# Latents as three products of 192 columns into one result, evacuated by one operation

### What does this kernel compute?

```python
# BATCH 1, SEQ 1024, CTX_LEN 256, D_MODEL 1024, KV_LORA 128, QK_ROPE 64, float32
h = rms_norm(x, norm_g) * (1.0 + scale) + shift          # likewise for the context tokens
u, g_pool, q_a, kv_a, g_mla, m_pool, m_mla = split_in(h @ w_in)
c_kv, k_rope = kv_a[..., :128], kv_a[..., 128:192]
kv = rms_norm(c_kv, kv_norm_g) @ w_kvb                    # per head: 128 key and 128 value columns
# softmax over all latent and context keys, scores = q_nope.k_nope + q_rope.rope(k_rope)
```

### What was edited?

Per feature tile, the product of xTH with high and low weights side by side (384 columns) and that of xTL with the high weights (192 columns) become three products of 192 columns, all summed into the same 192 columns of PSUM. The result then leaves by one scaling, in place of a scaling and a scaled addition of the second half.

```diff
@@ VectorE
             def latents_of(t):
                 dve.wait_ge(w_ps, W_AT["kv", t] + 1)
                 ps = bank(("kv", t))
-                settle(ts(kv[:, t, :], ps[:, 0:KVW], rstd[:, t:t + 1], None, ALU.mult))
-                stt(out=kv[:, t, :], in0=ps[:, KVW:2 * KVW], scalar=rstd[:, t:t + 1], in1=kv[:, t, :], op0=ALU.mult,
-                    op1=ALU.add).then_inc(w_free, 1)
+                ts(kv[:, t, :], ps[:, 0:KVW], rstd[:, t:t + 1], None, ALU.mult).then_inc(w_free, 1)
@@ TensorE
                     b, f = (2 * t + kt // 4) % XB, slice(kt % 4 * P, (kt % 4 + 1) * P)
-                    mm(ps[:, 0:2 * KVW], xTH[:, b, f], w[:, kt].rearrange("p a n -> p (a n)"), start=(kt == 0),
-                       stop=False)
-                    last = mm(ps[:, 0:KVW], xTL[:, b, f], w[:, kt, 0, :], start=False, stop=(kt == KT - 1))
+                    last = mm3(nc, ps[:, 0:KVW], xTH[:, b, f], xTL[:, b, f], w[:, kt, 0, :], w[:, kt, 1, :], kt == 0,
+                               kt == KT - 1)
```

### What does the profiler show before the change?

How to read it: one execution, slowest core, us unless ns; L and a number is a source line. 1 busy time by engine, 2 the same in 40 slices (tenths; PEclk the granted TensorE clock), 3 DMA queues, 4 the chain that set the end, 5 groups by cost and what they waited for, 6 DMA issues and landing times.

```text
span 340.2 us, 5141 instructions; the slowest of 8 cores (334.0 to 340.2 us)
## 1 busy us (share of the span) xinstructions
PE 315.0 (93%) x2004; PEld 273.0 (80%) x2004; DVE 227.3 (67%) x318; ACT 197.9 (58%) x272; POOL 151.3 (44%) x122
## 2 busy tenths in 40 slices
PE   8889899878997989999999999999999979899992
PEld 8766899668976978789888898898897869787781
DVE  1537577689999536965654647546449578878985
ACT  3734477673556948465747656745554635665543
POOL 2000640065799356453254425505523398077700
PEclk9979999977999999999999999999999979999997
DMA  7998977764688489764772763673662869573911
GB/s 165 314 320 246 318 276 289 248 228 175 177 273 240 133 262 319 280 220 142 153 268 107 247 171 121 233 248 132 204 190 77 286 245 255 220 241 132 308 64 62
DMA packets 11768, 73.04 MB, mean 215 GB/s; under 512 B 1568, under 2 KB 1696, under 8 KB 3552
## 3 DMA queue, kind: packets, MB, share of 16 engines
q1 hardware_dynamic: 11600, 72.18, 65.6%
q0 software_dynamic: 144, 0.52, 0.5%
HBM read 72.18 MB, written 0.52 MB: 214 GB/s over the span
## 4 chain that ended last, share of the span: by engine, by line
PE 66%; DVE 12%; DMA 7%; ACT 6%; POOL 4%; issue 4%; SPq 0%; DVEq 0%; ACTq 0%
PE psW L263 8%; PE psW L265 8%; PE psW L264 8%; PE psT L1407 6%; POOL wlo L592 4%; PE psW L1485 4%; DMA win<-in_win 4%; ACT whi L713 3%; DVE wlo L592 2%; DMA wraw<-in_stream 2%; PE psT L1623 2%; PE psS L1679 2%; PE psS L1678 2%; PE psS L1677 2%; PE psS L1680 2%
## 5 line engine op out<-in xcount | busy, mean ns | idle before, releaser
L592 POOL TENSOR_TENSOR wlo<-wraw,whi 128x512 fp32r<-128x512 f32 x90 | 127.6, 1450 | 136.0 <-ACT whi L713 136.0
L713 ACT ACTIVATE whi<-wraw 128x2048 fp32r<-128x2048 f32 x41 | 78.2, 1916 | 10.7 <-DMA wraw<-in_stream 8.8
L592 DVE TENSOR_TENSOR wlo<-wraw,whi 128x2048 fp32r<-128x2048 f32 (+1 forms) x19 | 45.3, 2389 | 24.3 <-ACT whi L713 24.3
L991 DVE TENSOR_TENSOR ptL<-psT,ptH 128x512 fp32r<-128x512 f32 (+1 forms) x48 | 27.2, 594 | 22.4 <-ACT ptH L713 22.4
L263 PE MATMUL psW<-whi,hTH 128*128 128x512 f32 (+1 forms) x88 | 36.3, 413 | 5.4 <-POOL wlo L592 5.1
L713 ACT ACTIVATE ptH<-psT 128x512 fp32r<-128x512 f32 (+1 forms) x48 | 23.5, 526 | 21.8 <-PE psT L1407 21.8
L265 PE MATMUL psW<-whi,hTL 128*128 128x512 f32 (+1 forms) x88 | 34.9, 397 | 0.0
L264 PE MATMUL psW<-wlo,hTH 128*128 128x512 f32 (+1 forms) x88 | 34.7, 394 | 0.0
L1225 DVE TENSOR_REDUCE nmax<-psS 128x1 f32<-128x1280 f32 x16 | 23.8, 1489 | 13.0 <-PE psS L1680 13.0
L887 ACT ACTIVATE E<-psS,nmax 128x1280 f32<-128x1280 f32 x16 | 21.3, 1332 | 12.7 <-DVE nmax L1225 12.6
L263 PEld LDWEIGHTS psW<-whi,hTH 128*128 128x128 f32 x88 | 17.6, 200 | 9.4 <-POOL wlo L592 2.3
(11 more groups left out here) (225 smaller groups left out, 776.9 us busy)
## 6 DMA issues: line engine op xcount, KB each, us to landing
wraw<-in_stream SPq DMA_DIRECT2D x58, 1024.0 KB, 6.6
wraw<-in_xk SPq DMA_DIRECT2D x5, 1024.0 KB, 8.3
row<-in_rows SPq DMA_DIRECT2D x6, 256.0 KB, 8.2
wv<-in_wv SPq DMA_DIRECT2D x1, 1024.0 KB, 10.0
wkv<-in_wkv SPq DMA_DIRECT2D x1, 768.0 KB, 16.9
win<-in_win POOLq DMA_DIRECT2D x1, 512.0 KB, 12.9
gate<-in_gate_b SPq DMA_DIRECT2D x1, 512.0 KB, 11.5
xo<-in_xk SPq DMA_DIRECT2D x1, 512.0 KB, 7.4
```

What stands on the lines that cost most here:

```text
L592: last = engine.tensor_tensor(lo(p)[:, cols], raw(p)[:, cols], hi(p)[:, cols].bitcast(F32), ALU.subtract)
L713: return nc.scalar.activation(out, x, ACT.Copy, scale=scale)
L991: return tt(out, x, h.bitcast(F32), ALU.subtract)
```

### How long did it take before?

| | |
|---|---|
| time before, median of 2 runs | 341.07 us (341.01 to 341.13) |
| profiled execution | 342.03 us, span of the slowest core 340.2 us (cores 334.0 to 340.2) |
| granted TensorE clock, by core | 0.974 to 0.991 |
| PE, PEld (matmul, weight load) busy | 315.0 us (93%), 273.0 us (80%), 2004 of each |
| DVE, ACT, POOL busy | 227.3 us (67%), 197.9 us (58%), 151.3 us (44%) |
| DMA | 73.04 MB, mean 215 GB/s |

### What happened to the run time?

Slower: a run takes 0.72% more time than it did.

The changed kernel takes 344.13 us at the median (before, in the same rounds, 341.37 us); the ratio is 1.0072, with an interval of 1.0053 to 1.0091, so 2.5 us more (1.8 to 3.1). The medians are over all executions; the ratio, and the times of the experiments, leave out those in which half of the chip or all of it ran some 4% longer at a lower granted clock. The profiled execution took 343.03 us, with spans of 336.2 to 341.1 us by core.

The account below looks back on a forecast made before the run. The prediction took PE, held by the least time between weight loads, as the limit of the latents; 3.1 + 0.4 - 1.3 = +2.2 us, with transfers perhaps taking back a few tenths, gave 343.1 us, range 340.8 to 344.8.

Parts of the forecast that it names:

- That PE is the limit there: Latents of tiles 0 to 7, 41 to 66 us: PE busy all 25.00 us, DVE has 17.64 us of work.
- The price of a step: Each feature step of the latents: three 192-column products take 0.333 us in place of 0.285 us, +0.048 us; +3.1 us for 64 steps.
- The modelled starts of the matmuls: Opposite case for the latents: a 192-column product costs 0.085 us, a step 0.256 us, time 337.7 us; chance about 0.15, whole or part.
- The second reading: Latents' feature steps, read from weight loads: at least 0.11 us from one load to the next, so 0.333 us a step.
- That tile 8 costs nothing: Latents of tile 8: they run while PE waits for a weight piece (4.53 us of POOL on the chain), no added time.
- Tile 9's 0.4 us: Latents of the last tile: the longer products add 0.4 us on the chain.
- VectorE's part: Spared DVE operations: two ahead of xTL at 40.02 us (about 0.9 us), one behind tile 9 (0.43 us and gap); -1.3 us.
- one or two tenths for transfers: Later in the kernel: some transfers wait for a fixed moment and may take a few tenths of the loss back.

### Why was the prediction right, but for two of its terms?

**The main cause.** The change adds one weight load of 128 x 128 float32 weights to each of 80 feature steps, and each load with its matmul takes at least 0.11 us of TensorE at the granted clock of 1.00 (2.4 GHz). Before, the loads of a step stood 0.11 and 0.17 to 0.18 us apart, 0.285 us for its two products of 384 and 192 columns; now it has three products of 192 columns, 0.11 us each, 0.335 us. The matmul half of the change alone, with both evacuations kept, lengthened the stage from the first evacuation to the last product of the adaLN rows, 50 steps, from 26.51 us to 29.09 and 29.05 us in its two traces; it is 29.05 us in the changed kernel, 0.05 us a step. Cutting the products further, to 128 columns, left that stage at 28.95 us. Products of 256 columns, which stand elsewhere in the kernel before, are as dense; its chain shows them so (start us, us, what):

```profile
85.53 0.11 PE psW L263
85.64 0.11 PE psW L264
85.76 0.11 PE psW L265
```

The 0.11 us goes with the width of the weights and isn't a fixed cost of a matmul. In the kernel before, at the granted clock of 1.00, 16 matmuls of 256 columns whose weights have only 32 columns take 1.00 us, 0.06 us each, while four matmuls of only 2 columns with weights of 128 columns take 0.47 us, 0.12 us each (PE's timeline, core 7):

```profile
64.13 1.07 PE L1461 MATMUL psS<-wraw,cond 128*32 128x256 f32 x16
65.13 0.61 PE L1446 MATMUL psO<-pick,ada_row 128*128 128x2 f32 x4
65.60 1.07 PE L1407 MATMUL psT<-ident,wraw 128*128 128x128 f32 x8
```

By the Trainium skill, page "TensorE: Matmul & The Clock Gate", section "LDWEIGHTS (loading the stationary operand)", a load takes, in nanoseconds, its columns divided by 1.2; for 128 columns that makes an estimate of 107 ns. The traces agree at the granted clock of 1.00, with 0.11 us from load to load. At 0.50 they don't: there the loads of the changed kernel's steps stood 0.21 us apart (core 4, tile 8, 70 to 74 us), and the measurement decides. The section "Weight-path perf modes — Fast Weight Load (FWL) and DoubleRow" of that page says that the fast form of the load doesn't come on for FP32 weights, and f32 is the type that the rows of the loads give; no run here tried a narrower type.

**That PE is the limit there: right.** The forecast took TensorE as the limit of the latents of tiles 0 to 7, since between 41 and 66 us PE was busy for all 25 us while VectorE had 17.6 us of work. With VectorE's second operation taken away alone, the stage from the first evacuation to the last adaLN product kept its 26.51 us.

**The price of a step: right, 0.048 us forecast, 0.050 measured.** The modelled starts of the matmuls (0.195 and 0.09 us apart) would have given 0.256 us for three narrow products and a gain. The distance of the weight loads, and a row of 64 matmuls of 128 columns that took 7.14 us (0.112 each), gave 0.333 us. The second reading was the right one. The forecast counted 64 steps of tiles 0 to 7. Of 62 the trace shows the price, by the distance from one turning of tokens to the next: 14 steps of tiles 0 and 1 took 5.22 us in place of 4.53, 0.7 us more, and the eight steps of a later tile 0.40 us more, 2.4 us for tiles 2 to 7.

**That tile 8 costs nothing: right.** In the changed kernel its last load on core 3 starts at 71.17 us, and the product of the query's latent behind it waits for GpSimd's low part of the weights, as before:

```profile
71.17 0.19 PEld L265 LDWEIGHTS psW<-wc,xTL 128*128 128x128 f32 x1
...
75.36 0.29 PEld L263 LDWEIGHTS psW<-whi,hTH 128*128 128x128 f32 x1 [3.42 <-POOL wlo L592]
```

**Tile 9's 0.4 us: not to be seen in the sum.** The forecast added 0.4 us for the last tile, whose products it took to be on the chain. The stage from the last adaLN product to the last evacuation, in which tiles 8 and 9 lie, is 18.26 us before and 18.25 after. On core 7 before, VectorE waited 0.69 us for tile 9's last product, so that tile was on the path:

```profile
82.00 0.55 DVE L1155 COPY kvb<-psS 128x384 f32<-128x384 f32 x1
83.23 0.42 DVE L1053 TENSOR_SCALAR kv<-psW,rstd 128x192 f32<-128x192 f32 x1 [0.69 <-PE psW L1487]
```

On core 7 after, VectorE came straight from the operation ahead, and the products were ready:

```profile
82.82 0.55 DVE L1153 COPY kvb<-psS 128x384 f32<-128x384 f32 x1
83.40 0.42 DVE L1053 TENSOR_SCALAR kv<-psW,rstd 128x192 f32<-128x192 f32 x1
```

Which of the two limits differs between the cores of one execution. Where VectorE didn't wait, the stage took 17.7 to 17.8 us, on two cores before and on six after: the longer products of tile 9 were hidden there behind VectorE's own work. Where it waited, the stage took 18.4 to 18.5 us before (six cores) and 19.3 and 20.0 after (two cores). The granted clock of the stage differs too: on core 7 before it is 0.84 from 66 to 88 us, and 0.50 from 77 to 80 us, under the products of the query's latent ahead of tile 9; on core 7 after it is 0.92. In the four traces of the kernels with one half of the change or with 128 columns the stage is 18.37, 18.80, 18.80 and 19.32 us, without an order by what was changed. Whether the change has a part in when the clock falls isn't settled, and so neither is what tile 9 costs where it is on the path.

**VectorE's part: wrong, 0.5 us in place of 1.3.** The forecast had 0.9 us for two operations ahead of xTL, the low part of the turned tokens, at 40 us, and 0.4 us for the one behind tile 9. The latter is there: from the last evacuation (tile 9's) to the first product of the query's heads (L1623 before), the operations behind tile 9, 3.88 us became 3.41 us (3.45 with the evacuation alone changed, 3.88 and 3.86 with the products alone changed). The former is not. The step that failed was to read the length of a chain's pieces as what goes away with them. On core 7 VectorE's four operations ended at 39.96 us and xTL began at 40.02 us; but ScalarE's xTH, which xTL needs as well, began at 39.32 us. Where VectorE is free, xTL begins 0.70 us after xTH (37.71 and 37.01 us with the evacuation alone changed), which here is 40.02 us too. Both inputs of xTL came at the same time, and the chain names only one. VectorE's and ScalarE's timeline before, core 7:

```profile
39.32 1.08 ACT L713 ACTIVATE xTH<-psT 128x512 fp32r<-128x512 f32 x2 [3.00 <-PE psT L1407]
...
39.54 0.42 DVE L1054 SCALAR_TENSOR_TENSOR kv<-psW,rstd,kv 128x192 f32<-128x192 f32 x1
40.02 1.29 DVE L991 TENSOR_TENSOR xTL<-psT,xTH 128x512 fp32r<-128x512 f32 x2
```

With the operations gone, the turning that waits for xTL still comes 2.17 to 2.18 us after the one before it, as it did with them.

**Why the sum held: in part by luck.** Two terms missed in opposite directions: VectorE gave 0.8 us less than forecast, and the 0.4 us of tile 9 don't show. What is left is 3.1 us for 62 to 64 steps less 0.5 us behind tile 9, 2.6 us, beside a measured 2.5 us (interval 1.8 to 3.1). The forecast was +2.2 us on 341.07, less one or two tenths for transfers, 343.1 us; measured were 344.13 us, against 341.37 us in the same rounds. The last long stage, from the query's first product to the last scores, was 204.33 us before and 203.90 after, but these 0.4 us aren't claimed for the change: it is 203.2 to 203.9 us in the traces of the other kernels too, whichever half they changed, and it differs by about 4 us between the cores of one execution.

### What carries over to other kernels?

Count weight loads, not columns alone: with 128 x 128 float32 weights at the granted clock of 1.00 a matmul of 128 to 256 columns cost 0.11 to 0.12 us here whatever its width, so splitting a wide product to save an evacuation pays only where the evacuating engine is the limit, or where the parts stay wide. How wide is an estimate, as no run tried it: products of 512 columns follow each other every 0.23 us (kernel before, core 7, 150 to 151 us), so two of 256 should cost about as much as one of 512. Take the spacing from the distance of weight loads in a dense row of the trace, not from the starts or ends of matmuls of mixed width. Before crediting an operation on the chain, look for the other inputs of what it releases: the gain ends where the next of them arrives.

### What did the hardware show beyond the expectation?

Taking a third of the columns out of 70 feature steps (192 to 128) changed no distance: 0.11 us from matmul to matmul at 128, at 192 and at 256 columns, all with 128 x 128 float32 weights and at the granted clock of 1.00. At a granted clock of 0.50 the distance doubled, and the width again didn't matter: 0.21 us with 192 columns (changed kernel, core 4, 70 to 74 us) and with 256 (kernel before, core 7, 77 to 80 us). A step of three products took 0.64 us there, and one of two products 0.53 us (kernel before, core 0, 67 to 69 us), so the price of the added load is twice as high. The weight loads of a step of the changed kernel at that clock, core 4:

```profile
70.01 0.33 PEld L263 LDWEIGHTS psW<-wc,xTH 128*128 128x128 f32 x1
70.22 0.33 PEld L264 LDWEIGHTS psW<-wc,xTH 128*128 128x128 f32 x1
70.44 0.33 PEld L265 LDWEIGHTS psW<-wc,xTL 128*128 128x128 f32 x1
70.65 0.33 PEld L263 LDWEIGHTS psW<-wc,xTH 128*128 128x128 f32 x1
```

And the stage from the first evacuation to the last adaLN product is nearly exact: 26.5 to 26.6 us on the eight cores before and 29.0 to 29.1 after, where the next stage differs by up to 2.3 us between cores of one execution.
